# A decoder layer with a product-key expert layer: the second half's attention scores directly behind its questions, eight v rows fetched at the end of selection, shorter last block and group, gelu tiles in pairs

## The chip, the cores and the metric

One core of a Trainium2 chip. The metric is the device time of one execution in microseconds, the median of several runs. All data are float32; products are made of three matmuls of split operands (high by high, low by high, high by low).

## The reference

One layer on a sequence of 1024 tokens of 1024 channels: token mixers, cross attention into 256 memory tokens (4 heads), then a product-key expert layer of 16384 single-neuron experts, then a last RMSNorm. The parts that the change touches:

```python
q = (h @ w_pq).reshape(b, s, PEER_HEADS, 2, PEER_HALF)          # 8 heads, 2 halves of 128
sc = jnp.einsum('bshpc,pnc->bshpn', q, sub_keys)                # 128 keys each
top_v, top_i = lax.top_k(sc, PEER_TOPK)                         # 16
cand = (top_v[..., 0, :, None] + top_v[..., 1, None, :]).reshape(b, s, PEER_HEADS, 256)
best_v, best_i = lax.top_k(cand, PEER_TOPK)                     # 16 experts a head and token
gate = jax.nn.softmax(best_v, axis=-1)
u = u_emb[e_blk]
a = jnp.einsum('bthkd,btd->bthk', u, h_blk)
act = jax.nn.gelu(a) * g_blk
return jnp.einsum('bthk,bthkd->btd', act, v_emb[e_blk])
```

## The kernel before

The tokens are cut into a first half (512, "picked") and a second (512, "dense"). For the first half the rows of `peer_u` and `peer_v` that each token picked are gathered by POOL (`fetch`, one indirect DMA for 128 tokens, 512 KB, 512 of them for u and 512 for v) and DVE makes a dot (`dots`, L2229) or adds a weighted row to `y` (`weigh_picks`, L2559; in the first steps of the last phase PE does three of four, L2678). For the second half PE multiplies with all 128 tiles of `peer_u` ("experts"), ACT takes gelu, SP stores the result to DRAM as `gelu_u` (`store_gelu`), and after selection the tiles are loaded again, weighted by gates and multiplied with all of `peer_v`.

**The retrieve phase** (`retrieve_phase`, from L1412). `tile_order` writes out the order of all 128-column weight tiles: `ask` (the queries of cross attention of a half, 8 tiles), `give` (its output projection, 8), `query(b, c)` (the questions of block b, 2), `expert`. SP loads a tile, ACT splits its high part one tile ahead (`ahead`, L1384), DVE or POOL the low (`split_low`, L1388), PE makes the product (L157 to L159) into one of four banks that go round in the order of `bank_order`, and ACT copies it. Block b selects for head b of the first half (b below 8) or head b - 8 of the second; DVE runs `body(b)`, in whose 12 places `beside(b, at)` puts tile splits and, in blocks 1 and 2, work of the second half's cross attention: `highest` (L2042) and `normalise` (L2047, L2050) of its eight score units, `outputs_low` (L2058), then the additions of `give`, the norm and the low parts of its result. Dots start in block 2. `STARTS` says at which tile each block's splits begin. `expert_at(b)` shares the 128 expert tiles out over the 13 blocks 3 to 15:

```python
    return KEYS * (min(max(b, FIRST_DENSE), BLOCKS) - FIRST_DENSE) // (BLOCKS - FIRST_DENSE)
```

PE writes its order by hand: `ask(1)`, turned rows of x, `ask(2)`, rows of h (which need the norm), `ask(3)`, `query(0, ·)`, `ask(4)`, `scores(0)` (L1737), `ask(5)`, `query(1, ·)`, `ask(6)`, `scores(1)`, `ask(7)`, `query(2, ·)`, then the units (scores L1654, turns L1665, `weigh` L1677), `scores(2)`, eight `give`. ACT follows in the same order (units: exponents L1842, turned probabilities L1852, outputs L1858; scores copied L1922). POOL waits for the last `weigh` and then fetches u rows into seven slots, each fetch waiting for the dot that frees its slot, with the low splits of `give(3)` to `give(7)` between the fetches.

**The spread and value phase** (`spread_value_phase`, from L2347). In 32 steps DVE and PE spread the second half's gates (DVE L2587, L2589, PE L2670) and the stage is stored to DRAM as `gates`, 2 MB at a time; beside it four v rows a step are weighed. v rows have 11 slots in these steps and 7 behind them. Then 32 groups: each is four gelu tiles weighted (DVE `weigh` L2568, high part ACT L2712, low part DVE L2572) and four 512 KB parts of `peer_v` (high ACT L2706, low DVE L2576) multiplied on PE. DVE's `body(g)` has 16 places, prepares group g + 1, and in each place adds its share of v rows:

```python
first, after = [FIRST_PICKS + (PICKS - FIRST_PICKS) * x // NG for x in (g, g + 1)]
```

The 384 rows behind the steps are 12 a group. A tile's load waits until the tile before it in its place is split (`alo_made`). At the end DVE adds eight banks to `acc` (L2635), ACT squares them, DVE sums the squares (L2631), PE adds over the partitions (L2698), and the norm and the stores follow.

## Time and profile before

| what | us |
|---|---|
| median of 3 runs | 3954.66 (3952.12 to 3956.5) |
| the profiled execution | 3942.38 |
| its span | 3940.6 |
| mixers and merge | 0 to about 1300 |
| retrieve phase | about 1300 to 2783 |
| spread and value phase | 2783 to 3940.6 |

PE is busy 3492.8 us of the span (89%), DVE 3104.3 (79%), ACT 1476.5, POOL 1923.2 (49%). The granted PE clock is 0.951 of full speed in the mean. The page's shares are means over stages that differ, so the table of stages is the place to start; in a row of groups stand busy time, mean nanoseconds of one, and after the second bar the idle time just before these instructions with what ended it.

### The profile page before, as it was taken

What the parts mean: (1) busy time and instruction counts of PE and PEld (TensorE: products, weight loads), DVE (VectorE), ACT (ScalarE), POOL (GpSimd) and SP (SyncE); (2) the same over time, 40 slices, a digit from 0 to 9 for tenths busy, and PEclk for the clock granted to TensorE, in tenths of its full rate; (3) what the DMA queues carried; (4) which work ended last, traced back from release to release, by engine and by line L of the source; (5) the groups of instructions that cost most, each with busy time, mean ns of one, the idle gap of its engine ahead of it and who ended that gap; (6) DMA issues with size and microseconds to landing.
All of it is one profiled execution on the core that took longest, in us unless ns stands there. A gap on an engine that the chain in (4) does not pass through costs nothing. (4 is left out here: it accounts for less than half of the span.)

```text
span 3940.6 us, 47587 instructions
## 1 busy us (share of the span) xinstructions
PE 3492.8 (89%) x15682; PEld 2687.0 (68%) x15682; DVE 3104.3 (79%) x5442; ACT 1476.5 (37%) x2494; POOL 1923.2 (49%) x1509
## 2 busy tenths in 40 slices
PE   6999999999799998878899899998698788889886
PEld 5766776677477876656777677776454676667764
DVE  4677776777763453589999999999686889989898
ACT  3456555565652343322323323322333222222222
POOL 1433444343322122155666666666465566666664
PEclk9999999999799999988999999998899899999998
DMA  2111111110263322288999999999899999999997
GB/s 87 49 49 50 43 54 44 49 50 34 79 218 134 107 93 86 80 299 308 366 371 366 373 367 377 375 368 367 324 417 402 341 393 397 394 400 398 399 396 286
DMA packets 300343, 964.50 MB, mean 245 GB/s; under 512 B 30657, under 2 KB 63681, under 8 KB 297025
## 3 DMA queue, kind: packets, MB, share of 16 engines
q0 software_dynamic: 147456, 536.94, 35.7%
q1 hardware_dynamic: 150336, 390.95, 27.4%
q10 hardware_dynamic: 2304, 33.56, 2.0%
q8 instruction: 128, 2.10, 0.2%
q14 instruction: 119, 0.97, 0.1%
HBM read 861.18 MB, written 100.14 MB: 244 GB/s over the span
## 5 line engine op out<-in xcount | busy, mean ns | idle before, releaser
L2526 POOL DMA_INDIRECT spread_vrow<-in_v_rows,shared_pick_rows x512 | 697.4, 1362 | 419.5 <-DVE spread_y L2559 223.4
L1594 POOL DMA_INDIRECT ret_urow<-in_u_rows,shared_pick_rows x512 | 675.2, 1319 | 429.3 <-DVE ret_urow L2229 257.4
L2229 DVE SCALAR_TENSOR_TENSOR ret_urow<-ret_urow,ret_h_rows 128x1024 f32<-128x1024 f32 x512 | 608.0, 1228 | 10.0 <-DMA ret_urow<-in_u_rows,shared_pick_rows 7.3
L2559 DVE SCALAR_TENSOR_TENSOR spread_y<-spread_vrow,shared_pick_coef,spread_y 128x1024 f32<-128x1024 f32 x416 | 525.4, 1282 | 67.1 <-DMA spread_vrow<-in_v_rows,shared_pick_rows 67.0
L157 PE MATMUL shared_carry<-ret_hhi,shared_w_hi 128*128 128x512 f32 x1152 | 468.7, 407 | 105.5 <-DVE ret_wlow L1388 59.5
L157 PE MATMUL spread_banks<-spread_ahi,spread_vhi 128*128 128x512 f32 x1024 | 418.0, 408 | 118.3 <-DVE spread_alo L2572 118.3
L157 PE MATMUL shared_carry<-shared_wide_hi,shared_w_hi 128*128 128x512 f32 x1152 | 459.1, 399 | 27.5 <-DVE shared_wide_lo L585 11.2
L158 PE MATMUL shared_carry<-ret_hlo,shared_w_hi 128*128 128x512 f32 x1152 | 462.3, 401 | 0.0
L158 PE MATMUL shared_carry<-shared_wide_lo,shared_w_hi 128*128 128x512 f32 x1152 | 454.7, 395 | 0.0
L159 PE MATMUL shared_carry<-shared_wide_hi,shared_w_lo 128*128 128x512 f32 x1152 | 454.0, 394 | 0.0
L158 PE MATMUL spread_banks<-spread_alo,spread_vhi 128*128 128x512 f32 x1024 | 411.8, 402 | 0.0
L159 PE MATMUL spread_banks<-spread_ahi,spread_vlo 128*128 128x512 f32 x1024 | 410.3, 401 | 0.0
L190 POOL TENSOR_TENSOR shared_w_lo<-shared_w_raw,shared_w_hi 128x1024 fp32r<-128x1024 f32 x78 | 203.6, 2611 | 387.6 <-ACT shared_w_hi L186 387.6
L157 PEld LDWEIGHTS shared_carry<-ret_hhi,shared_w_hi 128*128 128x128 f32 x1152 | 225.2, 195 | 170.1 <-issue 117.0
L636 DVE SCALAR_TENSOR_TENSOR shared_front<-mix_u,mix_cwj,shared_front 128x1024 f32<-128x1024 f32 x240 | 328.9, 1370 | 6.2 <-DVE mix_u L607 3.2
L157 PEld LDWEIGHTS spread_banks<-spread_ahi,spread_vhi 128*128 128x128 f32 x1024 | 200.4, 196 | 178.5 <-DVE spread_alo L2572 116.1
L159 PE MATMUL shared_carry<-ret_hhi,ret_wlow 128*128 128x512 f32 x768 | 310.3, 404 | 0.0
L159 PE MATMUL shared_carry<-ret_hhi,shared_w_lo 128*128 128x512 f32 x768 | 303.8, 396 | 0.0
L2712 ACT ACTIVATE spread_ahi<-spread_act 128x512 fp32r<-128x512 f32 x128 | 81.0, 633 | 593.4 <-DVE spread_act L2568 593.4
L157 PEld LDWEIGHTS shared_carry<-shared_wide_hi,shared_w_hi 128*128 128x128 f32 x1152 | 220.1, 191 | 80.4 <-issue 26.5
L158 PEld LDWEIGHTS shared_carry<-ret_hlo,shared_w_hi 128*128 128x128 f32 x1152 | 225.4, 196 | 45.5
L159 PEld LDWEIGHTS shared_carry<-shared_wide_hi,shared_w_lo 128*128 128x128 f32 x1152 | 219.7, 191 | 47.4
(300 smaller groups left out, 6839.5 us busy)
## 6 DMA issues: line engine op xcount, KB each, us to landing
spread_vraw<-in_peer_v SPq DMA_DIRECT2D x128, 512.0 KB, 13.4
ret_wraw<-in_peer_u SPq DMA_DIRECT2D x70, 512.0 KB, 6.8
gelu_u<-shared_front SPq DMA_DIRECT2D x128, 256.0 KB, 8.1
gates<-spread_stage ACTq DMA_DIRECT2D x16, 2048.0 KB, 10.5
spread_act<-gelu_u SPq DMA_DIRECT2D x128, 256.0 KB, 10.6
spread_graw<-gates SPq DMA_DIRECT2D x16, 2048.0 KB, 21.7
shared_w_raw<-in_peer_u SPq DMA_DIRECT2D x58, 512.0 KB, 6.8
shared_w_raw<-in_w_mix SPq DMA_DIRECT2D x56, 512.0 KB, 3.6
```

Source lines behind the costliest of these rows:

```text
L157: nc.tensor.matmul(out, whi, xhi, start=(first and i == 0), stop=False)
L158: nc.tensor.matmul(out, whi, xlo, start=False, stop=False)
L159: mm = nc.tensor.matmul(out, wlo, xhi, start=False, stop=(last and i == len(terms) - 1))
L190: self.nc.gpsimd.tensor_tensor(self.lo[:, slot], self.raw[:, slot], self.hi[:, slot].bitcast(F32), ALU.subtract).then_inc(self.lo_made, 1)
L636: nc.vector.scalar_tensor_tensor(out=ybuf[:, par], in0=u[:, par, t:t + T], scalar=cwj[:, par, t:t + 1], in1=ybuf[:, par], op0=ALU.mult, op ...
L1594: nc.gpsimd.indirect_dma_start(slots[s][:], None, u_rows, bass.IndirectOffsetOnAxis(tables.rows[:, t, hd * K + j:hd * K + j + 1], 0)).then ...
L2229: nc.vector.scalar_tensor_tensor(out=slots[s][:], in0=slots[s][:], scalar=1.0, in1=h_rows[:, t], op0=ALU.mult, op1=ALU.mult, accum_out=tab ...
L2526: nc.gpsimd.indirect_dma_start(v_slots[s][:], None, v_rows, bass.IndirectOffsetOnAxis(tables.rows[:, t, j:j + 1], 0)).then_inc(row_loaded[ ...
L2559: nc.vector.scalar_tensor_tensor(out=y[:, t], in0=v_slots[s][:], scalar=tables.coef[:, t, j:j + 1], in1=y[:, t], op0=ALU.mult, op1=ALU.add ...
L2712: nc.scalar.activation(ahi[g % 2][:, e], act[:, e], ACT.Copy).then_inc(ahi_made, 1)
```

## The change

- The order: `query(0, ·)` directly behind `ask(1)`, before the rows of h; `scores(0)` behind `ask(3)`; `ask(4)` to `ask(7)` directly behind it; then the units of the second half, with `query(1, 0)` in unit 2 and `query(1, 1)` in unit 5; `scores(1)`, `query(2, ·)` and `scores(2)` behind them. DVE does its part of the units in a function of its own (`second_half`) between `body(0)` and `body(1)`. The low splits of `query(0, ·)` stand inside the norm.
- `expert_at` gives the blocks 10.24 tiles each and the last one 6.
- gelu tiles leave by pairs (64 stores of 512 KB from three pair slots instead of 128 of 256 KB from five) and are loaded by pairs; a pair's load waits for both tiles before it.
- v rows have 11 slots all through, in a class `EarlyRows`; POOL fetches the first eight at the end of the retrieve phase, behind a wait for the last question. The last phase's memory is laid out anew, and `load_gates(1)` waits no longer for rows.
- `picks_of` shares the 384 rows out over 31.5 groups: 12.19 a group, 6 in the last.

```diff
-GELU_SLOTS = 5
+GELU_PAIRS = 3
 def expert_at(b):
-    return KEYS * (min(max(b, FIRST_DENSE), BLOCKS) - FIRST_DENSE) // (BLOCKS - FIRST_DENSE)
+    return min(KEYS, 2 * KEYS * (max(b, FIRST_DENSE) - FIRST_DENSE) // (2 * (BLOCKS - FIRST_DENSE) - 1))
...
-    tiles += ask(1, 0, 4) + query(0) + ask(1, 4, 6) + query(1) + ask(1, 6, NC) + query(2)
+    tiles += ask(1, 0, 2) + query(0) + ask(1, 2, NC) + query(1) + query(2)
...
+        asked_later = [[xT[:, 3 + i, half] for half in SIDE] for i in range(2)]
+        asked_of = lambda b: (asked if b <= FIRST_DENSE else asked_later)[b % 2]
+        pair_row = (7, 5, 6)
+        bent_out = lambda e: xT[:, pair_row[e // 2 % GELU_PAIRS], SIDE[e % 2]]
...
-        STARTS = [ORDER.index(("query", 1, 0)) - 1, ORDER.index(("query", 2, 0)), ORDER.index(("give", 1, 0))] + [ORDER.index(("expert", 1, expert_at(b)))
+        STARTS = [ORDER.index(("query", 2, 0)), ORDER.index(("query", 2, 0)), ORDER.index(("give", 1, 0))] + [ORDER.index(("expert", 1, expert_at(b)))
...
             def store_gelu(tile):
                 _, _, e = tile
-                sync.wait_ge(banks.emptied(tile), banks.turn(tile))
-                sync.dma_start(a_out[e // 4, :, e % 4], bent_out[e % GELU_SLOTS]).then_inc(gelu_stored[e % GELU_SLOTS], 16)
+                if e % 2:
+                    p = e // 2 % GELU_PAIRS
+                    for x in (e - 1, e):
+                        sync.wait_ge(banks.emptied(("expert", 1, x)), banks.turn(("expert", 1, x)))
+                    sync.dma_start(a_out[e // 4, :, e % 4 - 1:e % 4 + 1].rearrange("p e t -> p (e t)"), xT[:, pair_row[p]]).then_inc(gelu_stored[p], 16)
...
+            tile = ("query", PH - 1, 1)
+            pool.wait_ge(banks.filled(tile), banks.turn(tile))
+            for d in range(early.AHEAD):
+                t, j = early.order[d]
+                nc.gpsimd.indirect_dma_start(early.slots[d][:], None, v_rows, bass.IndirectOffsetOnAxis(tables.rows[:, t, j:j + 1], 0)
+                                             ).then_inc(early.row_loaded[d], 16)
...
-            ask(2)
-            pe.wait_ge(x_copied, GT)
-            pe.wait_ge(h2_made, NC)
-            for t in range(2):
-                turn_rows(t, h_turned, h_copied, t)
...
             for c in range(2):
                 query(0, c)
-            ask(4)
+            pe.wait_ge(x_copied, GT)
+            pe.wait_ge(h2_made, NC)
+            for t in range(2):
+                turn_rows(t, h_turned, h_copied, t)
+            ask(2)
+            for t in range(2, GT):
+                turn_rows(t, h_turned, h_copied, t)
+            ask(3)
             scores(0)
-            ask(5)
-            for c in range(2):
-                query(1, c)
-            ask(6)
-            scores(1)
-            ask(7)
-            for c in range(2):
-                query(2, c)
+            for k in range(4, NC):
+                ask(k)
             for u in range(UNITS + 1):
                 if u < UNITS:
                     scores_of(1, u)
                 if u in (3, 5, 7):
                     weigh(1, (u - 3) // 2)
+                if u in (2, 5):
+                    query(1, (2, 5).index(u))
                 if u:
                     turn(1, u - 1)
             weigh(1, XH - 1)
+            scores(1)
+            for c in range(2):
+                query(2, c)
             scores(2)
...
+            first_query = ORDER.index(("query", 0, 0))
+            tiles.split_low(dve, nc.vector, first_query)
             norms[0].finish(nc, dve)
+            tiles.split_low(dve, nc.vector, first_query + 1)
...
-            low_at = [STARTS[0]]
+            low_at = [STARTS[2]]
...
-                if b == 1:
-                    if 2 <= at < UNITS + 2:
-                        normalise(1, at - 2)
-                    if 1 <= at < UNITS + 1:
-                        highest(1, at - 1)
-                    if at in OUTPUTS_AT:
-                        outputs_low(1, OUTPUTS_AT[at])
...
+            QUERY_LOW_AT = {0: ("query", 1, 0), 2: ("query", 1, 1), 4: ("query", 2, 0), 6: ("query", 2, 1)}
+            def second_half():
+                for u in range(UNITS):
+                    highest(1, u)
+                    if u in QUERY_LOW_AT:
+                        tiles.split_low(dve, nc.vector, ORDER.index(QUERY_LOW_AT[u]))
+                    normalise(1, u)
+                    if u in (3, 5, 7):
+                        outputs_low(1, (u - 3) // 2)
+                outputs_low(1, XH - 1)
             for b in range(BLOCKS):
+                if b == 1:
+                    second_half()
                 body(b)
...
+class EarlyRows:
+    SLOTS, AHEAD, EARLY, BY_PE = 11, 8, 4, 3
+    def __init__(self, m, at):
+        picks, first = GT * PH * TOPK, self.EARLY * (TD // 16)
+        self.order, made_of = [], [0] * GT
+        for d in range(picks):
+            if d < first:
+                n, i = divmod(d, self.EARLY)
+                t = (self.BY_PE * n + i) % 2 if i < self.BY_PE else 2 + n % 2
+            else:
+                t = min((t for t in range(GT) if t != self.order[-1][0]), key=lambda t: made_of[t])
+            self.order.append((t, made_of[t]))
+            made_of[t] += 1
+        places = (44, 48, 52, 56, 76, 80, 84, 88, 124, 128, 180)
+        self.slots = [m.at(f"vrow{s}", [P, D], F32, at + 1024 * x) for s, x in enumerate(places)]
+        self.row_loaded = [m.sem(f"row_loaded{s}") for s in range(self.SLOTS)]
...
-        SV, SV_FIRST = 7, 11
+        SV = EarlyRows.SLOTS
...
-            first, after = [FIRST_PICKS + (PICKS - FIRST_PICKS) * x // NG for x in (g, g + 1)]
+            first, after = [min(PICKS, FIRST_PICKS + 2 * (PICKS - FIRST_PICKS) * x // (2 * NG - 1)) for x in (g, g + 1)]
...
+            def load_tiles(g, i):
                 if g:
-                    sync.wait_ge(alo_made, E * (g - 1) + e + 1)
-                sync.dma_start(act[:, e], a_out[g, :, e]).then_inc(a_loaded[e], 16)
+                    sync.wait_ge(alo_made, E * (g - 1) + 2 * i + 2)
+                sync.dma_start(act[:, 2 * i:2 * i + 2], a_out[g, :, 2 * i:2 * i + 2]).then_inc(a_loaded[i], 16)
...
-                if i == 1:
-                    last = [latest_first[s] for s in range(SV, SV_FIRST)]
-                    sync.wait_ge(weighed, max(upto[True][d + 1] for d in last))
-                    sync.wait_ge(picked, max(upto[False][d + 1] for d in last))
...
             for g in range(2, NG):
-                load_tile(g, 0)
-                load_tile(g, 1)
+                load_tiles(g, 0)
                 load_values(g, 0)
-                load_tile(g, 2)
                 load_values(g, 1)
-                load_tile(g, 3)
+                load_tiles(g, 1)
                 if g % 2 and g < NG - 1:
                     load_gates(g // 2 + 1)
...
-            for d in range(PICKS):
+            for d in range(EarlyRows.AHEAD, PICKS):
...
```

ACT in the retrieve phase from the copy of the second of `query(0, ·)` on, before. `shared_carry` is the product's bank, `shared_w_hi`, `shared_w_lo` and `ret_wraw` are weight tiles, `ret_sc` the scores, `ret_prob` the probabilities of the units:

```order
L1913 ACTIVATE shared_front<-shared_carry 128x512
L1384 ACTIVATE shared_w_hi_52<-ret_wraw_9582 128x1024
L1833 ACTIVATE shared_front<-shared_carry 128x512
L1384 ACTIVATE shared_w_hi<-ret_wraw_9583 128x1024
L1922 ACTIVATE ret_sc<-ret_side 128x512 x2
L1833 ACTIVATE shared_front<-shared_carry 128x512
L1384 ACTIVATE shared_w_hi<-shared_w_raw 128x1024
L1913 ACTIVATE shared_front<-shared_carry 128x512
L1384 ACTIVATE shared_w_lo<-shared_w_raw_51 128x1024
L1913 ACTIVATE shared_front<-shared_carry 128x512
L1384 ACTIVATE shared_w_hi_52<-ret_wraw_9582 128x1024
```

The same stretch of the changed kernel, from the two copies of `query(0, ·)` on:

```order
L1925 ACTIVATE shared_front<-shared_carry 128x512 x2
L1384 ACTIVATE shared_w_lo<-shared_w_raw_62 128x1024
L1843 ACTIVATE shared_front<-shared_carry 128x512
L1384 ACTIVATE shared_w_hi_63<-ret_wraw_9593 128x1024
L1935 ACTIVATE ret_sc<-ret_side 128x512 x2
L1843 ACTIVATE shared_front<-shared_carry 128x512
L1384 ACTIVATE shared_w_hi<-ret_wraw_9594 128x1024
```

And a piece of the changed kernel's units on ACT (exponents L1853, turned probabilities L1863, outputs L1869):

```order
L1853 ACTIVATE ret_prob,ret_xtotal<-ret_side,ret_xtop 128x256 x2
L1863 ACTIVATE ret_pT<-ret_side 128x2x256
L1925 ACTIVATE shared_front<-shared_carry 128x512
L1384 ACTIVATE shared_w_hi<-ret_wraw_9594 128x1024
L1853 ACTIVATE ret_prob,ret_xtotal<-ret_side,ret_xtop 128x256 x2
L1869 ACTIVATE ret_hhi_9602<-shared_carry 128x512 x2
L1863 ACTIVATE ret_pT<-ret_side 128x2x256
```

Between the questions' copies and the scores' (L1922 before, L1935 now) stands one `ask` copy as before, but it is that of `ask(3)` now and was that of `ask(4)`; the question copies of block 1 (L1913 before, L1925 now) came behind one more `ask` and now stand in the units.

DVE between the last instruction of `body(0)` (L2232) and `body(1)` in the changed kernel, where before `body(1)` followed at once and held the units' instructions; `ret_xtop` and `ret_prob` belong to the units, `ret_wlow` is the low part of a question's tile:

```order
L2232 SCALAR_TENSOR_TENSOR shared_pick_rows<-shared_front 128x4x16
L2055 TENSOR_REDUCE ret_xtop<-ret_side 128x2
L1388 TENSOR_TENSOR ret_wlow_9591<-shared_w_raw,shared_w_hi 128x1024
L2060 RECIPROCAL ret_xinv<-ret_xtotal 128x2
L2063 TENSOR_SCALAR ret_prob<-ret_prob,ret_xinv 128x256 x2
L2055 TENSOR_REDUCE ret_xtop<-ret_side 128x2
L2060 RECIPROCAL ret_xinv<-ret_xtotal 128x2
L2063 TENSOR_SCALAR ret_prob<-ret_prob,ret_xinv 128x256 x2
L2055 TENSOR_REDUCE ret_xtop<-ret_side 128x2
L1388 TENSOR_TENSOR ret_wlow_9592<-shared_w_raw_62,shared_w_lo 128x1024
L2060 RECIPROCAL ret_xinv<-ret_xtotal 128x2
```

The units' instructions (L2055, L2060, L2063) stand alone, with the tile splits of the next questions (L1388) between them; the selection of block 1 comes behind them.

SP in the value stage, groups 2 and 3, before (L2456 loads a gelu tile, L2471 a part of v, L2465 gates) and now (L2487, L2498, L2492):

```order
L2471 DMA spread_vraw<-in_peer_v 128x1024 x2
L2456 DMA spread_act<-gelu_u 128x512 x2
L2471 DMA spread_vraw<-in_peer_v 128x1024
L2456 DMA spread_act<-gelu_u 128x512
L2471 DMA spread_vraw<-in_peer_v 128x1024
L2456 DMA spread_act<-gelu_u 128x512
L2465 DMA spread_graw_23104<-gates 128x16x256
L2471 DMA spread_vraw<-in_peer_v 128x1024 x2
```

```order
L2487 DMA spread_act<-gelu_u 128x1024
L2498 DMA spread_vraw<-in_peer_v 128x1024 x2
L2487 DMA spread_act<-gelu_u 128x1024
L2492 DMA spread_graw_23057<-gates 128x16x256
L2498 DMA spread_vraw<-in_peer_v 128x1024 x2
```

The load of a group's first two gelu tiles stands first as before, now as one; the second pair stands behind two parts of v, where before its first tile stood behind one.

## Rows read from the trace of the kernel before

**Rows 1.** Page: the span and the instructions.
```profile
span 3940.6 us, 47587 instructions
```

**Rows 2.** Stages: length; PE, PEld, DVE, ACT, POOL busy; PE clock, DMA share, GB/s.
```profile
1788.00:2768.00 980.00, 886.64 (x3792) 722.03 (x3792) 964.64 (x2669) 289.26 (x361) 626.02 (x472) 0.95 0.98 366
...
2788.00:3047.00 259.00, 232.86 (x1408) 132.93 (x1408) 191.90 (x161) 99.90 (x228) 159.57 (x132) 0.97 1.01 411
3073.00:3888.00 815.00, 717.41 (x2977) 579.14 (x2978) 738.85 (x743) 199.87 (x249) 521.91 (x368) 0.95 1.02 392
```

**Rows 3.** Groups, DVE, 1800 to 2740: busy, mean ns | idle before.
```profile
L2229 DVE SCALAR_TENSOR_TENSOR ret_urow<-ret_urow,ret_h_rows 128x1024 f32<-128x1024 f32 x458 | 538.6, 1216 | 7.2 <-DMA ret_urow<-in_u_rows,shared_pick_rows 4.8 <-DVE ret_sc L2135 0.5
```

**Rows 4.** Waits, DVE, 2788 to 3047: total, times, longest us.
```profile
DVE spread_y L2559 <- DMA spread_vrow<-in_v_rows,shared_pick_rows: 61.2, 23, 12.9
```

**Rows 5.** Timeline, PE, 3030 to 3048: start, length, engine, line, operation.
```profile
3034.96 5.37 PE L2678 MATMUL spread_banks<-spread_vrow,spread_diag 128*128 128x512 f32 x12
...
3041.96 5.37 PE L2678 MATMUL spread_banks<-spread_vrow,spread_diag 128*128 128x512 f32 x12
```

**Rows 6.** Groups, DVE, 3073 to 3888.
```profile
L2559 DVE SCALAR_TENSOR_TENSOR spread_y<-spread_vrow,shared_pick_coef,spread_y 128x1024 f32<-128x1024 f32 x369 | 465.7, 1281 | 5.9 <-DMA spread_vrow<-in_v_rows,shared_pick_rows 5.7
L2576 DVE TENSOR_TENSOR spread_vlo<-spread_vraw,spread_vhi 128x1024 fp32r<-128x1024 f32 x123 | 150.6, 1225 | 70.3 <-ACT spread_vhi L2706 70.3
```

**Rows 7.** Waits, ACT, 3073 to 3888.
```profile
ACT spread_vhi L2706 <- DMA spread_vraw<-in_peer_v: 48.5, 25, 5.1
```

**Rows 8.** Timeline, PE and DVE, 1594 to 1790.
```profile
1594.13 1.95 PE L1737 MATMUL ret_side<-ret_keys,shared_front 128*128 128x128 f32 x16
1597.34 1.65 DVE L2130 MAX8 ret_top<-ret_sc 128x8 f32<-128x128 f32 x8 [30.76 <-issue]
...
1624.71 1.64 DVE L2130 MAX8 ret_top<-ret_sc 128x8 f32<-128x128 f32 x8
...
1639.07 1.89 PE L1654 MATMUL ret_side<-ret_kT,shared_front 128*128 128x256 f32 x8
...
1686.19 1.65 DVE L2130 MAX8 ret_top<-ret_sc 128x8 f32<-128x128 f32 x8 [0.35 <-ACT ret_sc L1922]
...
1788.50 1.64 DVE L2130 MAX8 ret_top<-ret_sc 128x8 f32<-128x128 f32 x8
```

**Rows 9.** Waits, PE, 1594 to 1686.
```profile
PE ret_side L1654 <- ACT ret_prob L1842: 6.6, 5, 1.8
PE shared_carry L157 <- DVE shared_w_lo L1388: 2.7, 2, 1.6
PE ret_side L1665 <- DVE ret_prob L2050: 2.4, 2, 1.5
```

**Rows 10.** Groups, DVE, 1686 to 1788.
```profile
L2229 DVE SCALAR_TENSOR_TENSOR ret_urow<-ret_urow,ret_h_rows 128x1024 f32<-128x1024 f32 x36 | 48.1, 1374 | 1.4 <-DMA ret_urow<-in_u_rows,shared_pick_rows 1.3
```

**Rows 11.** Timeline, DVE and POOL, end of the retrieve phase.
```profile
2776.08 0.22 DVE L2122 TENSOR_REDUCE ret_gate_total<-ret_expv 128x4 f32<-128x64 f32 x1 [7.51 <-ACT ret_expv L1926]
...
2783.10 0.24 POOL L2512 IOTA spread_iota<- 128x128 f16 x1 [22.66 <-POOLq L78]
```

**Rows 12.** DMA of 2788 to 3047.
```profile
DMA packets 22856, 106.34 MB, mean 411 GB/s; under 512 B 2670, under 2 KB 2670, under 8 KB 20843
```

**Rows 13.** Timeline, DVE, at 3065 and at 3082.
```profile
3065.15 0.69 DVE L2568 TENSOR_TENSOR spread_act<-spread_act,spread_graw 128x512 f32<-128x512 f32 x1 [21.90 <-DMA spread_graw<-gates]
...
3082.50 1.23 DVE L2576 TENSOR_TENSOR spread_vlo<-spread_vraw,spread_vhi 128x1024 fp32r<-128x1024 f32 x1 [1.65 <-ACT spread_vhi L2706]
```

**Rows 14.** Timeline, PE and DVE, from the last group on.
```profile
3887.72 0.50 PE L157 MATMUL spread_banks<-spread_ahi,spread_vhi 128*128 128x512 f32 x1 [1.09 <-DVE spread_alo L2572]
...
3908.30 1.88 DVE L2635 TENSOR_TENSOR spread_acc<-spread_acc,spread_banks 128x512 f32<-128x512 f32 x3
...
3919.08 2.08 PE L2698 MATMUL spread_banks<-spread_act,spread_ones 128*128 128x512 f32 x2 [11.35 <-DVE spread_act L2631]
```

**Rows 15.** Issues of one line, L2456, the gelu tiles' loads.
```profile
DMA to landing us min/median/max: 3.1/10.6/19.3
```

122 lines of the change are left out of this document (54 added, 68 removed).

## The prediction

> **What bounds the kernel now.** I read the stage table first [rows 2]; it cuts the span where the binding engine changes. From 1788 to 2768 us (selections, dots, experts) VectorE (DVE) is busy 964.6 of 980.0 us, TensorE (PE) 886.6. From 2788 to 3047 (gates spread, first v rows weighed) the DMA share is 1.01 at 411 GB/s and PE is busy 232.9 of 259. From 3073 to 3888 (value products) DVE is busy 738.9 of 815, PE 717.4, DMA share 1.02. What lies between and behind is chains. Then the idle time and the waits say who ends last. In the selection stage DVE stood 4.8 us for rows in all [rows 3], so DVE itself is the bound, and a faster DMA buys at most that. Between 2788 and 3047 DVE waits 61.2 us for v rows [rows 4], while a step of PE that waits for nothing takes 7.0 us (3034.96 to 3041.96, [rows 5]); 32 of them are 224 us and the stage takes 259: the transfers are the bound. In the value stage DVE's idle 76.2 us (5.9 + 70.3) stand nearly all before the low parts of the v tiles, which wait for ACT [rows 6], and ACT waited 48.5 us in 25 cases for those tiles' transfers, at most 5.1 each [rows 7].
>
> The sum is made against the profiled execution, 3942.38 us with a span of 3940.6 [rows 1]. The median shown is 3954.66, 0.3% above; I apply the difference to it.
>
> **The change part by part.**
>
> *1. Head 0's questions and scores first.* PE starts `scores(0)` at 1594.13, DVE's first selection starts at 1597.34 [rows 8]. In the new order PE runs neither `ask(2)` nor `ask(4)` ahead of these scores. Between them and the units at 1639.07 lie seven products and two scores of 1.95 us [rows 8] and 2.7 us of waiting [rows 9]: (44.9 - 3.9 - 2.7) / 7 = 5.5 us a product. Removed for good is `ask(4)`, 5.5; `ask(2)` only filled a wait for the norm that stays. Added: the first question is fed channel by channel by DVE's normalised pieces, between 0 and 5.5 over a plain product. I take 1.5, since most of the pieces are made when it starts: net **4**, `scores(0)` at 1590.1, the selection at 1593.3.
>
> *2. Second half's attention behind the questions, head 1 after it.* Now the eight units run from 1639.07, beside head 1's selection, until about 1683: head 2's selection starts at 1686.19, and from scores to a selection it takes 3.2 us (1594.13 to 1597.34, [rows 8]). In the new order PE does four more questions (22) behind `scores(0)` and reaches the units at 1613.8. DVE needs 27.4 us for head 0 now (1597.34 to 1624.71), less tile splits of 1.2 that move: 20 to 24; it is free at about 1613 to 1617, near enough. The units took 44; two questions, 11, now stand inside them. PE waited 6.6 + 2.4 us in that stretch [rows 9], so the questions hide between 0 and 9 of their 11: 46 to 55, and since only waits beside the two can be filled, I take 50.5: the units end at 1664.3. Head 1's scores add the 3.2. DVE then does head 1 alone, 20.9 (the 20 to 24 again, and no tile split is left for it): head 2 at 1688.4, 2.2 us **later** than now, because that selection no longer fills the units' waits. It is paid back one step on. DVE asks for the first u rows just as they are fetched: the 36 dots of 1686 to 1788 take 1374 ns in the mean and wait 1.3 us [rows 10], the 458 later ones 1216 ns [rows 3]: 36 x 0.158 + 1.3 = 7.0 us lost. With the fetch released by the units' end, 20 us before head 2's selection, all seven slots are full in time and this goes. POOL is the queue that this passes: the low halves of `give(4)` to `give(7)` stand behind its fetches, which wait for slots; PE is late for them by a microsecond or two, and waits for DVE behind them anyway. Head 3's selection starts at 1788.50 + 2.2 - 7.0 = 1783.7: **-5**. With the ends of each estimate: -12 to +5.
>
> *3. 10.24 experts a block, 6 in the last.* DVE splits the same 128 tiles, only earlier; it is the bound and its sum is equal. The last split stays at the last block's last place, so PE's last product, the exponent behind it on ACT and DVE's wait of 7.51 us at 2776.08 [rows 11] stay. **0**; -3 to +1.
>
> *4. gelu tiles in pairs.* 64 stores and 64 loads fewer. In the selection stage at most the 4.8 us of [rows 3]; I take 0. The value stage's part is in 6.
>
> *5. Eight v rows ahead.* POOL is idle for 22.7 us before 2783.10 [rows 11]; eight fetches of 1.2 us fit, and nobody waits for POOL there; they cost something only if DVE's last chain fell under 11 us. The spreading stage moves 106.34 MB at 411 GB/s [rows 12]; eight rows are 4.19 MB, 10.2 us. The first row holds DVE 12.9 us today [rows 4], the upper bound of one early arrival's worth. PE's step allows it (224 against 249). **-10**; bounds -14 and, were PE bound for the rest, -2. Behind the stage eleven slots instead of seven fill while the last gates are stored and reloaded, 21.9 us on the path (DVE's idle before 3065.15, [rows 13]): four more rows are 2.1 MB, 5 us of all the engines, shared: **+2** (0 to +5).
>
> *6. Value stage.* 384 rows over 31.5 groups instead of 32 are six more row sums before the last group, at 1.28 us [rows 6]: +7.7 on the engine that binds. Against it the part of DVE's waits that DMA causes: 5.7 for rows, and of the low parts' what exceeds the fixed: a low part waits 1.65 us for ACT in any case (3082.50, [rows 13]), 31 times, 51; 70.3 - 51 + 5.7 = 25 us are all that DMA costs. Of this more slots and larger pieces take some, I take 3. **+5**; -17 to +8.
>
> *7. The end.* Now row sums run until 3908.30, and only then DVE begins eight additions, whose banks PE filled one by one since 3887.72; the total's matmul starts at 3919.08 [rows 14]. With six sums in the last group DVE is ready at about 3901, follows PE bank by bank, and behind the last bank (20 us from 3887.72, 3907.7) stand one addition, one square and one sum, 2.2 us: 3909.9. **-9**; -10 to -5.
>
> Sum: -5 + 0 - 10 + 2 + 5 - 9 = **-17 us**: 3937.7.
>
> **One rule against the rows.** The loads of single gelu tiles land after 10.6 us at the median [rows 15], so they lie in a queue for most of that, and no wait of DVE is for a gelu tile: halving their number frees nobody. The Trainium skill, *DMA: Bandwidth & Descriptors*, section *Anatomy of one DMA*, gives each transfer a fixed 2.0 us beside bytes over 436 GB/s; by it the 128 transfers saved are 256 us of queue time. The trace does not show these as time of anybody; the sum goes by the rows.
>
> **The rivals.**
> *A, DMA gives more.* Pairs and four more slots take 22 of the 25 us that late transfers cost DVE in the value stage. For: DMA share 1.02 [rows 2]. Against: transfers that late stand behind the 2 MB of gates, which stay. -17 - 22 = -39: 3916. The rule above points here.
> *B, slower: a pair comes late.* The load of tiles 0 and 1 is issued once tile 1 is split, at place 5 of 16, and needed at place 0 of the next group: 11/16 of a group of 26.5 us (3065.15 to 3887.72 over 31, [rows 13, 14]), 18.2 us; tile 0 alone had 22.8. Landings reach 19.3 for one tile [rows 15]; a pair at twice the median takes 21.2. It decides from 18.2 on. In the 15 groups whose pair stands behind gates it costs 3.0 each, 45: 3983. Against it: today's second tile is issued at that same place, and is in time. The Trainium skill, same page, section *Queues, rings and completion order*, says that each DMA engine takes turns between queues packet by packet, so that more rows in flight slow these loads.
> *C, the units cost more.* With 55 for the units, nothing saved at the head, and `give(4)` to `give(7)` late enough to reach DVE, parts 1 and 2 give +5 instead of -5: 3948.
> *D, the early rows don't help.* PE or DVE paces the spreading stage once the first rows are there; part 5 gives -2: 3946.
>
> **How the numbers follow.** Forecast 0.60, A 0.11, B 0.07, C 0.11, D 0.11. A measurement of this kernel tells about 0.2%, 7.9 us, from no change. Faster by more: most of the forecast (0.57), A, and a part of C and D (0.09): 0.77. Within: 0.16. Slower: 0.07, all of B. The range reaches from A's 3916 to what C and D give at their worse ends, 3956; B is left out.
>
> **What the changed profile would show.** `scores(0)` near 1590; the units from about 1614 to 1664; head 2's selection near 1688, head 3's near 1784; dots of 1.21 us from the first on; no wait of DVE for v rows in the first steps of spreading, and that stage near 249 us; 31 groups in about 825 us; 22 us from the last group's start to the total's matmul instead of 31.4. It is wrong if head 3 starts after 1790, if the spreading stage stays near 259, or if DVE waits for gelu tiles.

## The result and the profile after

The changed kernel takes 3967.09 us (median of 19 runs, 3960.17 to 3981.47), the kernel before 3956.5 in 19 runs beside them. The ratio is 1.0032, 95% interval 1.0023 to 1.0042: slower by 0.3%, some 12.7 us, where 17 us less were forecast, and outside the range (3916 to 3956). The profiled execution took 3966.12 us. Its trace ends 23.8 us later than that of before; a good part of that difference is chance. The execution that was profiled of the kernel before, 3942.38 us, is faster than all 19 beside the result (3942.54 at the least), that of the changed kernel is at its median. So I keep to stages and read each in several traces.

```profile
span 3964.4 us, 47522 instructions
```

The stages of the changed kernel (selection, spreading, value), answering to [rows 2] (columns as there):

```profile
1795.00:2779.00 984.00, 879.52 (x3792) 717.20 (x3790) 964.26 (x2667) 289.88 (x361) 625.58 (x475) 0.95 0.98 365
2802.00:3056.00 254.00, 232.26 (x1408) 131.53 (x1408) 191.60 (x161) 99.61 (x228) 160.62 (x127) 0.97 1.01 408
3084.00:3916.00 832.00, 722.45 (x2977) 578.50 (x2978) 743.20 (x747) 199.88 (x249) 545.28 (x373) 0.94 1.01 387
```

The spreading stage is shorter, 254 us for 259 of before. The value stage holds as much work of DVE as before (743.2 us busy) in 832 us instead of 815, at 387 GB/s instead of 392. Where the time of DVE went there, groups and waits of 3084 to 3916, against [rows 6, 7]:

```profile
L2584 DVE SCALAR_TENSOR_TENSOR spread_y<-rows_vrow,shared_pick_coef,spread_y 128x1024 f32<-128x1024 f32 x374 | 471.0, 1279 | 0.0
L2601 DVE TENSOR_TENSOR spread_vlo<-spread_vraw,spread_vhi 128x1024 fp32r<-128x1024 f32 x123 | 150.5, 1224 | 88.8 <-ACT spread_vhi L2731 88.8
```
```profile
ACT spread_vhi L2731 <- DMA spread_vraw<-in_peer_v: 82.0, 28, 9.1
```

No row of v is late any more (5.7 us before), but the parts of `peer_v` are: ACT waits 82.0 us for them instead of 48.5, up to 9.1 at a time, and DVE 88.8 us behind ACT instead of 70.3. No wait is for a gelu tile, so the sign that the prediction gave for rival B did not come.

The second half's attention and the blocks around it, DVE and PE, answering to [rows 8]; the first row is the start of the first half's norm, from which I measure, since what lies ahead of it differs by chance (it starts at 1540.69 in the trace before):

```profile
1544.87 0.69 DVE L101 TENSOR_SCALAR shared_front<-shared_carry 128x512 f32<-128x512 f32 x1 [4.21 <-PE shared_carry L1653]
1562.69 0.77 PE L157 MATMUL shared_carry<-ret_hhi,shared_w_hi 128*128 128x512 f32 x1 [2.98 <-DVE ret_hlo L2099]
1594.26 1.95 PE L1741 MATMUL ret_side<-ret_keys,shared_front 128*128 128x128 f32 x16
1597.46 1.65 DVE L2142 MAX8 ret_top<-ret_sc 128x8 f32<-128x128 f32 x8 [27.39 <-issue]
1617.82 1.89 PE L1666 MATMUL ret_side<-ret_kT,shared_front 128*128 128x256 f32 x8
1671.63 1.65 DVE L2142 MAX8 ret_top<-ret_sc 128x8 f32<-128x128 f32 x8 [1.20 <-ACT ret_sc L1935]
1692.99 1.64 DVE L2142 MAX8 ret_top<-ret_sc 128x8 f32<-128x128 f32 x8
1795.06 1.64 DVE L2142 MAX8 ret_top<-ret_sc 128x8 f32<-128x128 f32 x8
```

From the norm's start: head 0's selection after 52.6 us (56.7 before), head 2's after 148.1 (145.5 before), head 3's after 250.2 (247.8). The rows at 1617.82 and 1671.63 are the start of the second half's units on PE and the selection of head 1, which DVE now does alone. And the last waits, DVE at the end of the retrieve phase and behind the spreading stage, answering to [rows 11, 13]:

```profile
2789.84 0.22 DVE L2134 TENSOR_REDUCE ret_gate_total<-ret_expv 128x4 f32<-128x64 f32 x1 [9.86 <-ACT ret_expv L1939]
3075.78 0.69 DVE L2593 TENSOR_TENSOR spread_act<-spread_act,spread_graw 128x512 f32<-128x512 f32 x1 [23.75 <-DMA spread_graw<-gates]
```

The end, PE and DVE, answering to [rows 14]: 27.0 us from the last group's first product to the total, 31.4 before, 22.2 forecast.

```profile
3915.77 0.50 PE L157 MATMUL spread_banks<-spread_ahi,spread_vhi 128*128 128x512 f32 x1 [1.79 <-DVE spread_alo L2597]
3929.86 1.87 DVE L2660 TENSOR_TENSOR spread_acc<-spread_acc,spread_banks 128x512 f32<-128x512 f32 x3
3934.28 0.69 DVE L2656 TENSOR_TENSOR spread_act<-spread_act 128x512 f32<-128x512 f32 x1 [2.55 <-ACT spread_act L2775]
3942.73 2.07 PE L2723 MATMUL spread_banks<-spread_act,spread_ones 128*128 128x512 f32 x2 [6.95 <-DVE spread_act L2656]
```

### The profile page after: what moved, and what is told of

Read it like the earlier page. It is cut to its first block and busy times, and to the rows that moved or that the text cites. A ratio compares the mean times of both kernels' runs of the same rounds, so it can differ in the third digit from the quotient of the medians.

```text
span 3964.4 us, 47522 instructions
## 1 busy us (share of the span) xinstructions
PE 3492.2 (88%) x15682; PEld 2680.9 (68%) x15682; DVE 3105.4 (78%) x5442; ACT 1476.0 (37%) x2494; POOL 1943.4 (49%) x1509
## 5 line engine op out<-in xcount | busy, mean ns | idle before, releaser
L2551 POOL DMA_INDIRECT rows_vrow<-in_v_rows,shared_pick_rows x504 | 712.2, 1413 | 406.9 <-DVE spread_y L2584 222.6
L2584 DVE SCALAR_TENSOR_TENSOR spread_y<-rows_vrow,shared_pick_coef,spread_y 128x1024 f32<-128x1024 f32 x416 | 524.2, 1279 | 53.9 <-DMA rows_vrow<-in_v_rows,shared_pick_rows 50.5
## 6 DMA issues: line engine op xcount, KB each, us to landing
spread_vraw<-in_peer_v SPq DMA_DIRECT2D x128, 512.0 KB, 12.9
spread_graw<-gates SPq DMA_DIRECT2D x16, 2048.0 KB, 25.1
```

What stands on the lines that cost most here:

```text
L2551: nc.gpsimd.indirect_dma_start(v_slots[s][:], None, v_rows, bass.IndirectOffsetOnAxis(tables.rows[:, t, j:j + 1], 0)).then_inc(row_loaded[ ...
L2584: nc.vector.scalar_tensor_tensor(out=y[:, t], in0=v_slots[s][:], scalar=tables.coef[:, t, j:j + 1], in1=y[:, t], op0=ALU.mult, op1=ALU.add ...
```

## The experiments

Each ratio is against the kernel before, run beside it on the same chip, with 9 to 12 executions of each (19 of the changed kernel). The stages are of one trace each and are worked out from the timelines: *block 3* from the norm's start to the fourth block's first selection, *selection* from there to the last gates' sum, *steps* from there to the last row sum of the spreading stage, *reload* to the first weighted tile, *value* to the last group's first product, *end* to the total's matmul, which ends the sum over the squares ahead of the last norm.

| kernel | ratio, 95% interval | block 3 | selection | steps | reload | value | end |
|---|---|---|---|---|---|---|---|
| before | 1 | 247.8 | 987.6 | 265.9 | 23.2 | 822.6 | 31.4 |
| changed | 1.0032, 1.0023 to 1.0042 | 250.2 | 994.8 | 260.9 | 25.0 | 840.0 | 27.0 |
| order_only | 1.0002, 0.9993 to 1.0011 | 250.0 | 990.1 | 267.1 | 22.9 | 822.1 | 31.5 |
| experts_only | 1.0002, 0.9990 to 1.0015 | 248.0 | 994.7 | 265.8 | 23.3 | 824.8 | 31.5 |
| early_only | 0.9998, 0.9986 to 1.0009 | 250.4 | 992.2 | 260.2 | 22.3 | 824.7 | 33.8 |
| slots11 | 1.0014, 1.0004 to 1.0024 | 248.7 | 989.8 | 261.3 | 25.1 | 830.3 | 33.0 |
| pairs_added | 1.0016, 1.0007 to 1.0024 | 250.3 | 994.6 | 262.7 | 22.7 | 833.2 | 33.9 |
| early_end | 1.0000, 0.9990 to 1.0009 | 250.8 | 992.4 | 263.2 | 22.6 | 828.4 | 27.3 |
| groups32 | 1.0037, 1.0025 to 1.0050 | 250.2 | 995.5 | 263.8 | 25.0 | 839.4 | 33.0 |
| slots7 | 1.0023, 1.0011 to 1.0035 | 250.7 | 994.6 | 260.9 | 22.8 | 834.3 | 27.1 |
| single_loads | 1.0021, 1.0008 to 1.0034 | 250.2 | 1002.0 | 261.1 | 25.1 | 837.2 | 27.0 |
| experts_back | 1.0026, 1.0013 to 1.0040 | 248.2 | 997.3 | 262.5 | 25.1 | 844.8 | 27.0 |
| low_later | 0.9978, 0.9967 to 0.9989 | 250.3 | 994.8 | 258.6 | 23.5 | 823.5 | 27.3 |
| dve_lows | 1.0015, 1.0004 to 1.0026 | 254.5 | 989.6 | 265.8 | 22.4 | 822.0 | 31.3 |
| after_gates | 1.0027, 1.0016 to 1.0039 | 248.5 | 1000.8 | 262.7 | 25.0 | 835.6 | 27.0 |
| gates_behind | 0.9986, 0.9976 to 0.9996 | 248.0 | 992.4 | 263.1 | 23.6 | 832.0 | 27.3 |
| gates_halves | 0.9999, 0.9986 to 1.0013 | 250.2 | 991.1 | 263.5 | 22.5 | 831.5 | 27.3 |
| end32 | 0.9972, 0.9962 to 0.9983 | 247.8 | 998.2 | 259.4 | 22.6 | 834.4 | 31.6 |

The column *selection* varies by 7 to 11 us between kernels whose code is the same there, block 3 by 3, steps by 5 among the kernels with early rows (258.6 to 263.8; 265.8 to 267.1 without them), value by 3 to 5; reload and end hardly vary. The trace of end32 is of the slowest of its twelve executions, 3957.25 us for a median of 3943.96, so its stages may be long by chance.

### The order alone

The kernel before with the changed kernel's order of tiles, its `second_half` and its `STARTS`, nothing else (the hunks on `tile_order`, `STARTS`, PE's and ACT's order, and DVE's units in the diff above).

> The kernel before with nothing but the new order (head 0's questions first, the second half's attention behind them and alone on VectorE). By the trace of the changed kernel the third block's selection starts 6.6 us later than before (1795.1 against 1788.5) and nothing of that is won back: ratio about 1.0017, scores of head 0 at 1594, units until 1669, block 2 at 1693, block 3 at 1795. The step of the prediction (-5 us, ratio 0.9988, block 3 at 1783.7) would need the first scores at 1590 and dots of 1.21 us in block 2. Rival: the 6.6 us of that one trace are chance, and block 3 starts within 2 us of 1788.5.

Measured: ratio 1.0002, so no cost and no gain is seen; the -5 us of the prediction and the +6.6 us of my first reading of two traces both lie outside the interval, -2.8 to +4.4 us. Three rows of its DVE timeline:

```profile
1541.94 0.69 DVE L101 TENSOR_SCALAR shared_front<-shared_carry 128x512 f32<-128x512 f32 x1 [4.21 <-PE shared_carry L1641]
1594.51 1.65 DVE L2130 MAX8 ret_top<-ret_sc 128x8 f32<-128x128 f32 x8 [27.38 <-issue]
1791.96 1.64 DVE L2130 MAX8 ret_top<-ret_sc 128x8 f32<-128x128 f32 x8
```

Head 0's selection comes 52.6 us after the norm's start, block 3's 250.0. In ten traces with the old order (dve_lows, which changes block 2, is left aside) these are 56.3 to 58.5 and 247.8 to 250.9, in the seven with the new one 51.0 to 52.6 and 248.2 to 250.6. What the head gains is given back by head 2's selection, which DVE reaches only after it has done head 1 alone, 21.4 us.

### Who slows the first dots

The kernel before, with DVE instead of POOL (GpSimd) making the low halves of `give(3)` to `give(7)`:

```diff
-        self.maker = [int(tile[0] in ("ask", "give")) for tile in self.order]
+        self.maker = [int(tile[0] in ("ask", "give") and not (tile[:2] == ("give", 1) and tile[2] > 2)) for tile in self.order]
...
-                if d >= ROWS_SLOTS - 1 and (d - ROWS_SLOTS + 1) % 3 == 0 and (d - ROWS_SLOTS + 1) // 3 + 3 < NC:
-                    give_low((d - ROWS_SLOTS + 1) // 3 + 3)
```

> The kernel before, but VectorE makes the low halves of give 3 to 7 itself instead of POOL. The prediction put 7 us of block 2 down to rows that come late (36 dots of 1374 ns in the mean against 1216). In both traces each long operation of VectorE there (2.3 to 3.6 us) overlaps one of POOL's splits (2.4 to 2.7 us). Theory 'POOL holds VectorE': here all dots of block 2 take 1.21 us and its selection, less five splits of 1.2 us that it now makes, is 5 to 7 us shorter: block 2 takes about as long as before (102 us). Theory 'late rows': the long dots stay and block 2 takes 6 us more.

In the kernel before, the timelines of DVE and of POOL at 1700 us already show the pairing. The first dot starts inside POOL's split, the second by the records 0.16 us ahead of one; both end 1.1 us behind the end of the split, about the time that a dot takes by itself:

```profile
1701.12 2.35 DVE L2229 SCALAR_TENSOR_TENSOR ret_urow<-ret_urow,ret_h_rows 128x1024 f32<-128x1024 f32 x1
...
1706.65 3.64 DVE L2229 SCALAR_TENSOR_TENSOR ret_urow<-ret_urow,ret_h_rows 128x1024 f32<-128x1024 f32 x1
```
```profile
1699.96 2.42 POOL L1388 TENSOR_TENSOR ret_wlow<-shared_w_raw,shared_w_hi 128x1024 fp32r<-128x1024 f32 x1
...
1706.81 2.40 POOL L1388 TENSOR_TENSOR ret_wlow<-shared_w_raw,shared_w_lo 128x1024 fp32r<-128x1024 f32 x1
```

Block 2's dots in the changed kernel, and then in dve_lows, where POOL makes no split there (groups of DVE):

```profile
L2241 DVE SCALAR_TENSOR_TENSOR ret_urow<-ret_urow,ret_h_rows 128x1024 f32<-128x1024 f32 x36 | 48.7, 1396 | 0.1
```
```profile
L2227 DVE SCALAR_TENSOR_TENSOR ret_urow<-ret_urow,ret_h_rows 128x1024 f32<-128x1024 f32 x36 | 42.4, 1219 | 0.7 <-DMA ret_urow<-in_u_rows,shared_pick_rows 0.6
L2063 DVE TENSOR_TENSOR shared_front<-shared_front,shared_carry 128x512 f32<-128x512 f32 x8 | 5.5, 684 | 9.4 <-PE shared_carry L159 9.4
```

In the changed kernel the rows are all there (0.1 us idle) and the dots are as slow as before, 1396 ns. Without POOL's splits they take 1219. So POOL held DVE, not the rows. The block as a whole takes 108.9 us instead of the 102 that this theory expected: DVE now also waits 9.4 us for PE's `give` products, whose low halves it makes itself one place ahead. The ratio is 1.0015 (1.0004 to 1.0026). The mechanism stands; the edit is no gain. The Trainium skill, *SBUF — State Buffer*, section *Summary: rules for kernel authors*, says that a DVE operation with two SBUF inputs and a GpSimd operation that reads SBUF do not run side by side: the second to be issued waits until the first has finished. The rows above agree, with 2.35 us for a dot of 1.21.

### The short last block, and the experts' share

`expert_at` as before in the changed kernel (experts_back), and the new one alone in the kernel before (experts_only).

> The changed kernel with the expert tiles shared out as before (9.85 a block, the last one like the others). In the changed kernel TensorE waits 8.9 us before its last expert product, which then lasts 8.1 us instead of 5.7, and VectorE's wait for the last gates is 9.4 to 9.9 us in four traces instead of 7.5. Theory 'short last block': the idle time lowers the granted clock; here the last product takes 5.7 us again, the last wait is 7.5 to 8.2, and the row waits of the selection stage fall from 11 to between 6 and 9: the stage (block 3 to the last gates) takes about 989 us instead of 995. Rival 'pairs': the stores of 512 KB make the row waits, so only the last wait changes, 2 us.

> The kernel before with nothing but 10.24 expert tiles a block and 6 in the last. Theory 'short last block': last wait about 9.5 us instead of 7.5, selection stage 990 to 993 us instead of 987.6, ratio about 1.0008. The prediction's step said 0 (7.5 us and 987.6). Rival 'pairs': only the 2 us of the last wait.

Ratios 1.0026 and 1.0002. The last wait is 7.5 us in the first and 10.1 in the second; in twelve traces with the old share it is 7.5 to 9.1, in six with the new one 9.4 to 10.2. PE in experts_only, the last expert product, and the granted clock while it runs (0.67 of full speed), then the same stretch of the kernel before (1.00):

```profile
2775.72 0.77 PE L157 MATMUL shared_carry<-ret_hhi,shared_w_lo 128*128 128x512 f32 x1 [9.03 <-DVE ret_wlow L1388]
```
```profile
2776.00:2784.00 8.00, 8.00 (x26) 6.35 (x26) 0.17 (x1) 0.00 (x0) 0.00 (x0) 0.67 0.00 0
```
```profile
2768.20:2773.80 5.60, 5.60 (x26) 4.57 (x27) 0.37 (x1) 0.00 (x0) 0.00 (x0) 1.00 0.11 43
```

With six tiles in the block PE idles 9.0 us ahead of the last product (1.5 before), the clock is at its lower level (1.2 of 2.4 GHz) for part of the product, which lasts 8.3 us instead of 5.7 (8.1 in the changed kernel), and the last gates come about 2 us later. The clock also falls with the old share: in low_later and end32 PE idles 3.0 and 2.9 us there, the granted clock is 0.77 and the product takes 7.3 us. On the whole time experts_only shows nothing.

The selection stage did not fall in experts_back (997.3 us), so that expectation failed. Over all 18 traces it is 994.6 to 1002.0, 997.1 in the mean, in the seven kernels that store gelu tiles in pairs, and 987.6 to 998.2, 992.1 in the mean, in the eleven that store single ones. The prediction's part 4 put nothing here; some 5 us may belong to the pairs' stores, which no run separates from their loads. The row waits of this stage, 11 to 18 us with pairs and 6 to 15.5 without, overlap, and what sets them stays open.

### What lengthens the value stage

Three parts taken from the changed kernel, then each put alone on top of early_only, which is the kernel before with the eight early rows and seven slots behind the first 128:

```diff
# groups32
-            first, after = [min(PICKS, FIRST_PICKS + 2 * (PICKS - FIRST_PICKS) * x // (2 * NG - 1)) for x in (g, g + 1)]
+            first, after = [FIRST_PICKS + (PICKS - FIRST_PICKS) * x // NG for x in (g, g + 1)]
# slots7
-        slot_of = [d % SV for d in range(PICKS)]
+        slot_of = [d % SV if d < FIRST_PICKS else (d - FIRST_PICKS) % 7 for d in range(PICKS)]
# single_loads
...
-                load_tiles(g, 0)
+                load_tile(g, 0)
+                load_tile(g, 1)
                 load_values(g, 0)
+                load_tile(g, 2)
                 load_values(g, 1)
-                load_tiles(g, 1)
+                load_tile(g, 3)
```

> The changed kernel with the v rows shared out over 32 groups of 12 again. If six more row sums ahead of the last group cost 6 x 1.28 = 7.7 us there and the short last group gives back what the trace shows (31.4 us from its start to the total before, 27.0 now: 4.4), this kernel is about 3 us faster than the changed one; if row sums displaced only waits for v parts, it is 4 us slower. Both are small: the trace of the last group decides the 4.4, the value stage's length the 7.7.

> The changed kernel with seven v slots instead of eleven behind the first 128 rows. In the changed kernel VectorE waits 88.8 us for the low parts of v in the value stage (70.3 before), and gates land after 25.1 us at the median (21.7 before). Theory 'rows in flight': the four more rows delay the gates and the v parts behind them; then here the wait falls to about 70 to 76, gates land after about 22, and the kernel is 8 to 13 us faster than the changed one. Rival 'pairs' (the 512 KB load of two gelu tiles stands right ahead of the gates): no change here. VectorE's waits for rows may come back, 5.7 us.

> The changed kernel with single loads of gelu tiles in the value stage in the old order (stores stay in pairs). Theory 'rows in flight': no change, wait for the low parts stays near 89 us. Rival 'pairs': the wait falls to about 70 to 76, the kernel is 8 to 13 us faster than the changed one, and the v parts' longest landing goes from 31.1 back to about 27.5.

Measured: taking the pairs' loads or the four slots away gives some 0.1% each (1.0021 and 1.0023 for 1.0032; the intervals overlap), the 32 groups give nothing (1.0037). They put five row sums, 6.4 us, behind the start of the last group (by the changed kernel's formula its last group has seven rows, not six), the stage is as long as in the changed kernel (839.4 for 840.0), and the wait for low parts is 94.1 instead of 88.8. So row sums there only fill waits. Put on by themselves:

> The kernel before with nothing but the eight v rows fetched at the end of selection and the memory layout that this needs; seven slots behind the first 128 rows as before, single gelu tiles, 32 groups. Spreading steps take 261 us instead of 266 (measured in three traces of the changed kernel), reload 22.8, value stage 822 as before, and the end 31.5 or 33 by the slots in which ACT squares y: about 5 us faster than before, ratio 0.9988. If the layout or the early fetch costs something of its own, it shows in the selection stage's end.

> As early_only (the kernel before with the eight early rows), but eleven v slots all through, as in the changed kernel; single gelu tiles, 32 groups, order and experts of before. If the slots cost by themselves what taking them from the changed kernel gave (value stage 840.0 to 834.3, reload 25.0 to 22.8), then here the value stage takes about 830 us (824.7 in early_only), the reload 25, VectorE waits about 80 us for the low parts and none for rows, and the kernel is 5 to 8 us slower than early_only. Rival: only together with pairs do they cost anything; then 825.

> As early_only, but gelu tiles stored and loaded in pairs as in the changed kernel; seven slots, 32 groups, order and experts of before. If pairs cost by themselves (834.3 in the trace with pairs and 31.5 groups, 828.4 in the one with single tiles and 31.5 groups), the value stage takes about 830 us instead of 824.7, by longer waits for the v parts behind a pair and the gates; the prediction's steps for it were 0 in selection and a gain of up to 3 us here. Selection stage: 990 to 997 whatever the theory.

early_only: ratio 0.9998, steps 260.2 for 265.9 as expected, but the whole is no faster than before beyond the measurement. Its end is 2.4 us longer: ACT squares y in slots that the last rows still use, so the banks' squares start later and DVE waits 2.54 us for the first. slots11: 1.0014, value 830.3 for 824.7, reload 25.1 for 22.3. pairs_added: 1.0016, value 833.2. Over early_only these are 0.16% and 0.18%, each uncertain by about 0.15%, and together 0.34%: they suffice for the 0.32% of the changed kernel, if all other parts add up to nothing. pairs_added has the stores in pairs too, and no run took both parts away at once. DVE's waits of the value stage in the three, in this order:

```profile
DVE spread_vlo L2590 <- ACT spread_vhi L2720: 72.3, 40, 4.8
...
DVE spread_y L2573 <- DMA rows_vrow<-in_v_rows,shared_pick_rows: 5.8, 9, 1.6
```
```profile
DVE spread_vlo L2590 <- ACT spread_vhi L2720: 84.8, 42, 6.0
```
```profile
DVE spread_vlo L2594 <- ACT spread_vhi L2724: 81.2, 44, 4.9
...
DVE spread_y L2577 <- DMA rows_vrow<-in_v_rows,shared_pick_rows: 5.9, 9, 1.3
```

### Whether DVE or the transfers bind the value stage

low_later is early_end (below) with one number changed: the first low part of v stands one place later in DVE's order. gates_behind is low_later with the gates behind the third v part, gates_halves has one half of them ahead of it and one behind, after_gates is the changed kernel with the second edit.

```diff
-            LOWS = (4, 8, 12)
+            LOWS = (5, 8, 12)
```
```diff
-                if g % 2 and g < NG - 1:
-                    load_gates(g // 2 + 1)
                 load_values(g, 2)
+                if g % 2 and g < NG - 1:
+                    load_gates(g // 2 + 1)
```

> As early_end, with the first low part of v in each group one place later in VectorE's order (place 5 instead of 4). VectorE waits there 1.65 us in each of 31 groups, since ACT makes that high part only behind the high part of the tile weighted one place before: 51 us in all. If the value stage is bound by VectorE's chain, these waits go and the stage takes about 790 us instead of 828; if it is bound by transfers (DMA share 1.02), they turn into waits for rows and v parts, and it takes 815 to 828.

> The changed kernel with the load of gates behind the third v part of its group instead of ahead of it. In the changed kernel nine waits for low parts of v exceed 2 us (2.7 to 7.8, 40 us in all), all in the groups whose v parts stand behind gates. Theory 'gates burst': these fall below 15 us in all, the value stage takes about 825 instead of 840, and the kernel is 10 us or more faster than the changed one, level with the kernel before. Theory 'all bytes': the waits only move to other parts, the stage stays within 5 us of 840.

> low_later with the gates behind the third v part. There 14 late low parts cost 62.6 us, the stage takes 823.5. Theory 'gates burst': waits fall to 30 or less, the stage to about 795, ratio about 0.991. Theory 'all bytes': within 5 us of 823, ratio 0.998.

> low_later with the gates in two loads of 1 MB, one ahead of the third v part and one behind it. Theory 'gates burst': between low_later and gates_behind, or as good as the latter: stage 795 to 815. Theory 'all bytes': 818 to 828.

low_later is the first version that beats both kernels: ratio 0.9978 (0.9967 to 0.9989), 0.22% below early_end. But the waits of up to 1.65 us, 48.5 us in all in early_end's trace, give only 4.9 us of the stage in the trace and 9 by the ratios: they are gone, and late v parts take their place (62.6 us in 14 cases, up to 8.5, where early_end had 15.2 us in five). DVE's waits in low_later and in gates_behind:

```profile
DVE spread_vlo L2590 <- ACT spread_vhi L2738: 62.6, 14, 8.5
DVE spread_act L2582 <- DMA spread_graw<-gates: 22.2, 1, 22.2
DVE spread_y L2573 <- DMA rows_vrow<-in_v_rows,shared_pick_rows: 10.8, 17, 2.8
```
```profile
DVE spread_act L2582 <- DMA spread_act<-gelu_u: 70.8, 13, 9.0
DVE spread_y L2573 <- DMA rows_vrow<-in_v_rows,shared_pick_rows: 8.0, 16, 1.1
```

With the gates moved no v part is late, and the gelu tiles behind them are instead, 70.8 us in 13 cases; the stage takes 832.0, ratio 0.9986 (0.9976 to 0.9996). In halves: 831.5, 0.9999 (0.9986 to 1.0013), waits of the same kind. after_gates: the late low parts go (45.1 us in 31 waits of at most 1.6), 38.3 us of waits for gelu tiles come, the stage takes 835.6 and the ratio is 1.0027 (1.0016 to 1.0039), no better than the changed kernel beyond the measurement. Whichever load stands behind the 2 MB is late by about the same amount, so the theory "gates burst" is refuted.

"All bytes" does not come out whole either. It expected the stage within 5 us of 823 in gates_behind and at 818 to 828 in gates_halves; 832.0 and 831.5 came. Fewer bytes bring nothing: groups32 moves 320.6 MB in this stage and the changed kernel 323.8, in 839.4 and 840.0 us, and end32 moves 2.4 MB less than low_later in 11 us more, where 3 to 8 us less were expected (with the doubt about its trace said above). So the rate is not fixed. It is 382 to 393 GB/s over this stage in the 18 traces, and higher in its middle, in the changed kernel and in low_later:

```profile
3100.00:3880.00 780.00, 679.52 (x2801) 544.05 (x2800) 694.50 (x697) 184.95 (x230) 513.79 (x351) 0.94 1.02 391
```
```profile
3100.00:3880.00 780.00, 690.05 (x2846) 554.27 (x2845) 709.37 (x713) 188.66 (x235) 547.94 (x361) 0.93 1.03 398
```

What is shown is that DVE's row sums and its short waits do not set the length of the stage: each time they shrank, waits for late loads took their place. That the DMA engines could carry no more is not shown: in low_later they carry more than in the changed kernel.

### The end

early_only with 31.5 groups, and in the last one DVE adds the finished banks between the row sums. ACT squares five banks ahead of y.

```diff
+            BANK_AFTER = {1: 0, 2: 1, 4: 2, 5: 3}
+            def last_body():
+                d0 = picks_of(NG - 1, 0, 1)[0]
+                for i, d in enumerate(range(d0, PICKS)):
+                    weigh_picks(d, d + 1)
+                    if i == 0:
+                        low(NG - 1, NQ - 1)
+                    if i in BANK_AFTER:
+                        add_bank(BANK_AFTER[i])
...
```

> As early_only, with 31.5 groups of v rows and, in the last group, VectorE's additions of the finished banks between the row sums instead of behind them; ACT squares the first five banks before the sums of y, in slots that no last row uses. TensorE's last product ends 20 us after the last group's start, and one addition, one square and one sum follow: about 23 us from the last group's start to the total (31.4 before, 27.0 in the changed kernel). If the value stage is bound by transfers, the six more rows in it cost 3.1 MB at 391 GB/s, 8 us; if by VectorE, they fill waits. Ratio between 0.997 and 0.999.

> low_later with 32 groups of 12 rows, so twelve rows in the last group, the first four banks added between them, and the sums of y squared by ACT between the last bank squares. The value stage loses 6 rows of 512 KB: 8 us shorter if it is bound by bytes (about 815), and by 3 to 4 if early_end against early_only (828.4 against 824.7) holds. The end: 24.6 us of VectorE's own work plus the last hand-overs, about 27 us, as in low_later with 27.3, if the interleaving works; 31 if not. Ratio about 0.997.

early_end: 1.0000 (0.9990 to 1.0009), end 27.3 us, not 23. The additions do follow the banks, but ACT's four sums of y squared (4.3 us) stand between the fifth and the sixth bank's square, and DVE waits 2.97 us for it. end32 has twelve rows in the last group; its end takes 31.6 us, so the 27 that were expected of interleaving did not come, and its value stage takes 834.4 in this trace, not 815 to 820. The ratio is 0.9972 (0.9962 to 0.9983), as expected, but neither of the steps that led to it shows in the trace. It is the same as low_later within the intervals. Both beat the kernel before and the changed one.

## Why the prediction was wrong

Point by point, by its own steps:

- **Part 1, the head: the number by luck.** Head 0's selection is 4.1 us earlier from the norm on (4 forecast). The prediction has PE run neither `ask(2)` nor `ask(4)` ahead of these scores, but the new order still runs `ask(2)` there. `ask(4)` went, and `ask(2)`, which had filled a wait, came onto the path for it. The gain is that the first question starts on the norm's first pieces, 17.8 us behind its start (1562.69 less 1544.87, above), where before PE began to turn the rows 21.9 us behind it (less 1540.69), as this row of the timeline before shows:

```profile
1562.60 1.25 PE L1684 MATMUL ret_side<-ret_ident,shared_front 128*128 128x128 f32 x8 [3.16 <-issue]
```

- **Part 2, the units: right. The first dots: wrong.** The units take 51.1 us (1617.82 to the scores at 1668.90; 50.5 forecast), and head 2 comes 2.6 us later than before (2.2). The 7 us that should be paid back are not, and head 3's selection starts at 1795.06 (1790.9 if the norm had started as before), behind the 1790 that the prediction named as a sign of being wrong: I had put the dots' 1374 ns down to rows that come late, because a wait for rows of 1.3 us stood beside them. dve_lows shows that they are POOL's splits. Parts 1 and 2: 0 instead of -5 (order_only).
- **Part 3: near 0, with 2 us at the lower clock** in the last product, which I had not seen.
- **Part 4: put at 0; perhaps +5** in the selection stage, by the means of seven and eleven traces above. It is not separated by a run.
- **Part 5: -5 instead of -10.** The bytes fell as forecast, by 4.2 MB (106.65 MB from 2783 to 3043 before, 102.48 from 2795 to 3048 in early_only), but so did the rate. In its first 20 us the changed kernel moves 318 GB/s where the kernel before moved 372, by the two rows below (before, then changed): 1.1 MB, 2.6 us at 411 GB/s. The other half of the missing 5 us I can't place, and a single trace of this stage is uncertain by as much; 14 traces with early rows are 4.5 us shorter in the mean than four without. The reload costs +1.8 (2 forecast), and slots7 shows it goes with the four slots.

```profile
2783.00:2803.00 20.00, 10.68 (x44) 6.12 (x44) 6.49 (x6) 5.68 (x12) 14.79 (x17) 0.69 0.96 372
```
```profile
2797.00:2817.00 20.00, 10.53 (x43) 6.32 (x44) 13.78 (x12) 5.68 (x12) 7.07 (x8) 0.63 0.83 318
```

- **Part 6 is the step that failed: +17.4 in the trace where +5 was forecast.** "The engine that binds" was taken to be DVE, since its busy time and its fixed waits fill the stage; so six row sums (five, by the formula) were to cost 7.7 and better-supplied transfers to gain 3. groups32 and low_later show that neither row sums nor fixed waits of DVE count for much: other waits take their place. The gain of 3 had the wrong sign: slots11 and pairs_added show that four more rows in flight and gelu tiles in pairs cost 5.6 and 8.5 us of this stage in their traces, and the v parts are late. DMA share 1.02 stood in [rows 2]; I used it as an argument for rival A and not for its opposite.
- **Part 7: -4.4 instead of -9.** DVE is ready for the banks at 14.1 us (13 forecast, with six rows instead of seven). It then needs 10.3 us for eight additions, seven sums and the norm's steps, where the forecast left 9 and had it follow PE bank by bank. It also waits 2.55 us for ACT, which squares y only behind the last rows, into slots that these use, and has the banks' squares behind that in its queue.

Of the rivals, A (more from DMA) has its sign reversed. B had the direction right, and its chance of 0.07 was too low, but not the place: the v parts are late and not the gelu tiles, and a pair lands after 7.0 us at the median in the changed kernel where B took 21.2. C's 5 us more on the head and the units did not come (order_only). D, that the early rows bring 2 us instead of 10, lies nearer to the 5 measured than the forecast does.

What stays open: why eleven rows in flight or gelu tiles in pairs lower the rate. The bytes of the value stage are the same in early_only, slots11 and pairs_added (321 MB), their means 389, 387 and 385 GB/s. POOL's queue (q0) and SP's (q1) in the three, in this order (packets, MB, share of the 16 engines' time):

```profile
q0 software_dynamic: 52599, 191.56, 59.0%
q1 hardware_dynamic: 66009, 129.13, 42.5%
```
```profile
q0 software_dynamic: 52695, 191.90, 58.9%
q1 hardware_dynamic: 65453, 128.56, 42.2%
```
```profile
q0 software_dynamic: 52628, 191.67, 58.4%
q1 hardware_dynamic: 56785, 128.82, 41.9%
```

Both shares times the stage are 837, 839 and 836 us: the packets took the same time to within 0.4%, and with pairs they stood further apart. A v part lands after 12.9 us at the median in pairs_added and 13.4 in early_only, and DVE still waits longer, which points to loads that are issued late, not to slow ones. No run tests this, nor which wait of SP it would be.

The Trainium skill, *DMA: Bandwidth & Descriptors*, section *Queues, rings and completion order*, has the engines take turns between queues packet by packet, by which more rows in flight take turns from v parts. slots11 agrees, with 14.2 us from issue to landing of a v part for 13.4, and does not show the turns themselves. By the Trainium skill's section *Anatomy of one DMA* on the same page, larger transfers should have gained. That section is about transfers that GpSimd issues, and the gelu tiles are SP's; pairs_added is slower by 0.18%, so the measurement speaks against that use of it here.

## What to carry to other kernels

Where a stage's DMA share is at 1, ask of each engine wait whether another would take its place: short waits of 48.5 us were removed here and gave 5 to 9. More prefetch depth and larger transfers are no free gain then; here each cost about 0.2%. And compare two traces from a common event close to the edit, and a stage in several traces: here the whole traces differ by 23.8 us and the medians by 10.6.

## What was not expected of the hardware

A dot of DVE that overlaps an elementwise operation of POOL on SBUF waits for its end inside its own time (2.35 and 3.64 us for 1.21), and the profile shows no wait for it: a group's mean above that of its like (1374 ns for 1216) is the sign. And 9.0 us without work ahead of one product went with a granted clock of 0.67 in it, 8.3 us for 5.7; 3.0 us without work, in low_later, with 0.77 and 7.3 us.
